# Fp32-grade gate and up projections of a SwiGLU feed-forward layer by Strassen's seven quarter products

**Trace summary.** One profiled execution on the slowest core, in us unless ns is written; L12 is line 12 of the kernel. 1 busy time (PEld: TensorE's weight loads), 2 busy tenths in 40 slices (PEclk: granted clock), 3 DMA queues, 4 the chain that ended last, 5 costly groups with the idle time before them and its releaser, 6 DMA issues.

```text
span 1240.6 us, 17118 instructions
## 1 busy us (share of the span) xinstructions
PE 1225.5 (99%) x7092; PEld 1011.8 (82%) x7092; DVE 435.7 (35%) x772; ACT 450.8 (36%) x670; POOL 588.6 (47%) x280
## 2 busy tenths in 40 slices
PE   9999999999999999999999999999999999999997
PEld 7877887888888888887777889888788888888886
DVE  5556526201011100127679845654511111010105
ACT  4176725322223221215544455542532233221111
POOL 4253444943444343545744347444684444435341
PEclk9999999999999999999999999999999999999999
DMA  7241042333332333332353333124233222324231
GB/s 253 96 142 63 11 161 69 102 102 102 102 100 74 105 122 109 102 102 65 87 125 115 98 107 95 27 69 137 67 103 102 85 92 95 102 85 136 85 102 68
DMA packets 106064, 122.96 MB, mean 99 GB/s; under 512 B 18946, under 2 KB 80580, under 8 KB 105988
## 3 DMA queue, kind: packets, MB, share of 16 engines
q1 hardware_dynamic: 98244, 118.56, 29.8%
q10 hardware_dynamic: 7744, 3.32, 1.1%
HBM read 117.93 MB, written 3.70 MB: 98 GB/s over the span
## 4 chain that ended last, share of the span: by engine, by line
PE 95%; DVE 3%; ACT 1%; issue 1%; ACTq 1%; DVEq 0%
PE bank L1671 27%; PE bank L1673 27%; PE bank L1672 27%; PE bank L2103 4%; PE bank L1702 1%; PE bank L1703 1%; PE bank L1715 1%; DVE stats L1245 1%; DVE x_tm L1243 1%; PE bank L1934 1%; PE bank L2212 1%; PE bank L2049 1%; ACTq L471 1%; ACT w_hi L817 0%; PE bank L2195 0%
## 5 line engine op out<-in xcount | busy, mean ns | idle before, releaser
L682 POOL TENSOR_TENSOR w_lo<-w_raw,w_hi 128x1024 fp32r<-128x1024 f32 (+1 forms) x200 | 470.9, 2376 | 543.2 <-ACT w_hi L817 518.3
L1671 PE MATMUL bank<-x_hi,w_hi 128*128 128x512 f32 x880 | 344.3, 391 | 0.0
L1672 PE MATMUL bank<-x_lo,w_hi 128*128 128x512 f32 x880 | 342.5, 389 | 0.0
L1673 PE MATMUL bank<-x_hi,w_lo 128*128 128x512 f32 x880 | 342.5, 389 | 0.0
L817 ACT ACTIVATE w_hi<-w_raw 128x1024 fp32r<-128x1024 f32 (+1 forms) x200 | 196.3, 1032 | 206.9 <-issue 160.3
L1671 PEld LDWEIGHTS bank<-x_hi,w_hi 128*128 128x128 f32 x880 | 165.2, 188 | 35.1 <-issue 0.8
L1673 PEld LDWEIGHTS bank<-x_hi,w_lo 128*128 128x128 f32 x880 | 165.2, 188 | 34.6
L1672 PEld LDWEIGHTS bank<-x_lo,w_hi 128*128 128x128 f32 x880 | 165.2, 188 | 33.7
L1252 DVE TENSOR_TENSOR f_ab<-bank,f_ab 128x512 f32<-128x512 f32 x44 | 30.4, 692 | 364.8 <-PE bank L1673 364.8
L1673 PE MATMUL bank<-w_hi,h_lo 128*128 128x512 f32 x352 | 136.9, 389 | 0.0
L1671 PE MATMUL bank<-w_hi,h_hi 128*128 128x512 f32 x352 | 136.9, 389 | 0.0
(11 more groups left out here) (296 smaller groups left out, 1251.9 us busy)
## 6 DMA issues: line engine op xcount, KB each, us to landing
w_raw<-ffn_w_gate_dram SPq DMA_DIRECT2D x22, 1024.0 KB, 5.1
w_raw<-ffn_w_up_dram SPq DMA_DIRECT2D x22, 1024.0 KB, 5.1
w_raw<-ffn_w_down_dram SPq DMA_DIRECT2D x20, 1024.0 KB, 5.0
w_raw<-od_w_in_dram SPq DMA_DIRECT2D x16, 1024.0 KB, 5.9
w_raw<-ev_w_in_dram SPq DMA_DIRECT2D x8, 1024.0 KB, 6.1
w_raw<-ev_w_out_dram SPq DMA_DIRECT2D x4, 1024.0 KB, 5.1
w_raw<-od_w_out_dram SPq DMA_DIRECT2D x4, 1024.0 KB, 5.1
x_fm<-x_fm_dram SPq DMA_DIRECT2D x8, 256.0 KB, 6.6
```

What stands on the lines that cost most here:

```text
L682: pool.tensor_tensor(w_lo[:, b % 2, c], w_raw[:, b % 2, c], w_hi[:, b % 2, c].bitcast(F32), ALU.subtract).then_inc(w_lo_ready, 1)
L1671: pe.matmul(out_ap, st[0], mv_[0], start=start, stop=False)
L1672: pe.matmul(out_ap, st[0], mv_[1], start=False, stop=False)
L1673: return pe.matmul(out_ap, st[1], mv_[0], start=False, stop=stop)
```

**Starting point.**

- time, median of 3: 1242.1 us (1241.82 to 1242.98)
- span of the profiled execution: 1240.6 us
- PE busy: 1225.5 us, 99%
- PEld (weight load) busy: 1011.8 us, 82%
- DVE (VectorE) busy: 435.7 us, 35%
- ACT (ScalarE) busy: 450.8 us, 36%
- POOL (GpSimd) busy: 588.6 us, 47%
- granted TensorE clock: full in all 40 slices
- the chain that ended last: PE 95%, DVE 3%, ACT 1%, issue 1%

**Computes.**

```python
def _swiglu(x, w_gate, w_up, w_down):
    return (jax.nn.silu(x @ w_gate) * (x @ w_up)) @ w_down

def reference(...):
    for layer in range(DEPTH):
        ...
        x = _layer_norm(ALPHA * x + mix, ln1_g[layer], ln1_b[layer])
        x = _layer_norm(ALPHA * x + _swiglu(x, ffn_w_gate[layer], ffn_w_up[layer], ffn_w_down[layer]),
                        ln2_g[layer], ln2_b[layer])
    return x
```

**Modification.** In each feed-forward layer the first two hidden tiles of gate and of up stay plain products, but in two halves of 256 tokens, with the activations turned by halves. The other 20 tiles go by pairs: 256 hidden features by 1024 inputs by 512 tokens are cut in halves in each direction, and the eight quarter products of gate (and of up) become seven of 128 features by 512 inputs by 256 tokens, each 12 matmuls of 256 columns. VectorE makes four sums of weight quarters for each block (S1 to S4), and once per layer the sums of activation quarters are made (T1 to T4, one of them on GpSimd). What of two products is shared is accumulated in PSUM in a chain (U: products 1, 6, 5, 3), of which ScalarE copies the states in between, and VectorE adds the rest in float32. Each quarter operand is split for itself: high by ScalarE, low by GpSimd (for S3 by VectorE), into a ring of eight places of 512 columns. The hidden tiles are kept in float32 and split during the last pair and the down projection.

```diff
@@ -170,6 +170,23 @@
...
+PRODUCTS = [("gate", 1), ("gate", 2), ("gate", 4), ("gate", 6), ("up", 1), ("gate", 7), ("gate", 5), ("up", 6),
+            ("up", 2), ("gate", 3), ("up", 5), ("up", 4), ("up", 7), ("up", 3)]
+NPROD = len(PRODUCTS)
+LEFT = {1: "W11", 2: "W12", 3: "S4", 4: "W22", 5: "S1", 6: "S2", 7: "S3"}
+RIGHT = {1: "X11", 2: "X21", 3: "X22", 4: "T4", 5: "T1", 6: "T2", 7: "T3"}
+CHAIN = {1: "U", 6: "U", 5: "U", 3: "U", 2: "Z", 4: "W", 7: "Y"}
+FIRST_LEFT = [(n, side) for n in ("gate", "up") for side in ("W11", "W21", "W12", "W22")]
+NFIRST = len(FIRST_LEFT)
+SUMS = ("S1", "S2", "S3", "S4")
+LOW_BY_VECTOR = ("S3",)
+PAIRS = list(range(2, KF, 2))
+NOPER = NFIRST + NPROD * len(PAIRS)
...
@@ -181,11 +198,17 @@
     tiles = range(NT)
     def ln(i):
-        u.extend(("xT", i, k) for k in range(KD))
+        if i % 2 == 0:
+            u.extend(("xT", i, k) for k in range(KD))
     def ffn(layer):
-        for f in range(0, KF, 2):
-            u.extend([("gate", layer, f), ("gate", layer, f + 1), ("up", layer, f), ("up", layer, f + 1)])
+        i = 2 * layer + 1
+        u.extend(("xH", i, 0, j) for j in range(4))
+        u.extend([("gate", layer, 0), ("gate", layer, 1)])
+        u.extend(("xH", i, 1, j) for j in range(4))
+        u.extend([("up", layer, 0), ("up", layer, 1)])
+        for f in PAIRS:
+            u.extend(("pr", layer, f, name, p) for name, p in PRODUCTS)
         for half in range(2):
             u.extend(("down", layer, half, t) for t in tiles)
...
@@ -390,8 +421,15 @@
         here[0] = ARENA
-        h_hi = sb("h_hi", [P, KF, SEQ], F32R)
-        h_lo = sb("h_lo", [P, KF, SEQ], F32R)
+        h_at = here[0]
+        h_raw = sb("h_raw", [P, KF, SEQ])
+        h_lo = sb("h_lo", [P, KF, SEQ], F32R, at=h_at)
+        xt_hi = sb("xt_hi", [P, 3, 4, SEQ // 2], F32R)
+        xt_lo = sb("xt_lo", [P, 3, 4, SEQ // 2], F32R)
+        w_sum = sb("w_sum", [P, 2, 4, 512])
+        u_copy = sb("u_copy", [P, 2, 2, SEQ // 2])
+        xf = sb("xf", [P, KD, SEQ], at=h_at + 6 * SEQ * 4)
+        x_sum = sb("x_sum", [P, 4, 4, SEQ // 2], at=h_at + 14 * SEQ * 4)
...
@@ -485,9 +523,116 @@
...
+        HT = SEQ // 2
+        HALVES = [slice(0, HT), slice(HT, SEQ)]
+        def operand(layer, o):
+            b0 = first_block[("gate", layer, 0)]
+            at_ = (o // 4 + w_slot(b0)) % 2, o % 4
+            if o < NFIRST:
+                name, side = FIRST_LEFT[o]
+                return b0 + (name == "up"), side, at_, (name, layer, 1)
+            i, n = divmod(o - NFIRST, NPROD)
+            name, p = PRODUCTS[n]
+            return b0 + 2 * (i + 1) + (name == "up"), LEFT[p], at_, ("pr", layer, PAIRS[i], name, p)
...
+        def place_free(e, layer, o):
+            if o >= 8:
+                full(e, operand(layer, o - 8)[3])
...
+            def operands_low(layer, o0, o1):
+                for o in range(o0, o1):
+                    if operand(layer, o)[1] in LOW_BY_VECTOR:
+                        continue
+                    hi, lo = operand_at(layer, o)
+                    operand_high(pool, layer, o)
+                    pool.tensor_tensor(lo, operand_in(layer, o), hi.bitcast(F32), ALU.subtract).then_inc(s["op_lo_pool"], 1)
+            def gate_and_up(layer):
+                operands_low(layer, 0, NFIRST)
+                pool.wait_ge(s["xh_lo"], 8 * (layer + 1))
+                pool.tensor_tensor(x_sum[:, 3, :, :], xf[:, 4:KD, HT:SEQ], xf[:, 0:4, HT:SEQ], ALU.subtract)\
+                    .then_inc(s["x3_sum"], 1)
+                operands_low(layer, NFIRST, NFIRST + 3)
+                hi, lo = xr_all("T3")
+                pool.wait_ge(s["xt_hi_ready"], 4 * layer + 3)
+                pool.tensor_tensor(lo, x_sum[:, 3, :, :], hi.bitcast(F32), ALU.subtract).then_inc(s["xt_lo_pool"], 1)
+                operands_low(layer, NFIRST + 3, NOPER)
...
+            def operand_to_high(layer, o):
+                b, side = operand(layer, o)[0:2]
+                if side[0] == "W":
+                    act.wait_ge(w_landed[b % 2], 16 * (b // 2 + b % 2))
+                else:
+                    act.wait_ge(s["sums"], sums_count(b, side))
+                if o % 4 == 0 and o < 8:
+                    b0 = first_block[("gate", layer, 0)]
+                    act.wait_ge(*block_end[b0 - 2 + o // 4])
+                    low_weights_all(act, b0 - 2 + o // 4)
+                place_free(act, layer, o)
+                act.activation(operand_at(layer, o)[0], operand_in(layer, o), ACT.Copy).then_inc(s["op_hi"], 1)
             def round_x(i):
@@ -836,8 +1031,22 @@
                         take(act.activation(f_ab[:, k % 4, :], bank(("xT", i, k))[:, :], ACT.Identity, scale=scale,
                                             bias=bias), ("xT", i, k))
-            def layer_norm(i):
-                for t in range(NT):
+            def round_half(i, hf, js):
+                gcol = 32 * ((i + 1) % 2) + 8 * ((i - 1) // 2)
+                for j in js:
+                    key = ("xH", i, hf, j)
+                    full(act, key)
+                    for k in (2 * j, 2 * j + 1):
+                        scale, bias = (lnc[:, c + k:c + k + 1] for c in (gcol, gcol + 16))
+                        src = bank(key)[:, HALVES[k % 2]]
+                        act.activation(x_hi[:, k, HALVES[hf]], src, ACT.Identity, scale=scale, bias=bias)\
+                           .then_inc(s["xh_hi"], 1)
...
+            def copy_chain(layer, f, name, p, into):
+                key = ("pr", layer, f, name, p)
+                full(act, key)
+                take(act.activation(u_copy[:, int(name == "up"), into, :], bank(key)[:, 0:HT], ACT.Copy)
+                     , key)
+            def hidden_high(layer, f):
+                h_tile_free(act, layer, f)
+                if f < 2:
+                    taken(act, ("up", layer, f))
+                else:
+                    act.wait_ge(s["h_part"], 20 * layer + f // 2 * 2)
+                    taken(act, ("pr", layer, f // 2 * 2, "up", 3))
+                act.activation(h_tile(f), h_raw[:, f, :].rearrange("p (c n) -> p c n", c=2), ACT.Copy)\
+                   .then_inc(s["h_hi_ready"], 1)
             def ffn(layer):
...
@@ -1244,16 +1563,131 @@
                 taken(dve, key)
                 dve.bn_stats(stats[:, t, half, :], cols).then_inc(s["half_stats"], 1)
-            def ffn(layer):
-                for f in range(KF):
-                    n = layer * KF + f
+            def weight_sums(b, names):
+                layer, f = blocks[b][0][1:3]
+                dve.wait_ge(w_landed[b % 2], 16 * (b // 2 + b % 2))
+                parts = {"S1": ("W21", "W22", ALU.add), "S2": ("S1", "W11", ALU.subtract),
+                         "S3": ("W11", "W21", ALU.subtract), "S4": ("W12", "S2", ALU.subtract)}
+                for name in names:
+                    if f > 2:
+                        old = [o for o in range(NOPER) if operand(layer, o)[0:2] == (b - 2, name)][0]
+                        operand_low(dve, layer, old)
+                    one, two, op = parts[name]
+                    for side in (one, two):
+                        if side[0] == "S":
+                            dve.wait_ge(s["sums"], sums_count(b, side))
+                    one, two = (in_raw(b, side) if side[0] == "W" else sum_of(b, side) for side in (one, two))
+                    dve.tensor_tensor(sum_of(b, name), one, two, op).then_inc(s["sums"], 1)
+            def operand_to_low(layer, o):
+                hi, lo = operand_at(layer, o)
+                operand_high(dve, layer, o)
+                dve.tensor_tensor(lo, operand_in(layer, o), hi.bitcast(F32), ALU.subtract).then_inc(s["op_lo_dve"], 1)
...
+            def into_ffn(layer):
+                b1 = first_block[("gate", layer, 0)] + 2
+                dve.wait_ge(s["xh_lo"], 8 * (layer + 1))
+                x11, x12, x21, x22 = (xf[:, k:k + 4, HALVES[c]] for k in (0, 4) for c in range(2))
+                done = 3 * layer
+                for n, (one, two) in enumerate(((x12, x11), (x22, x_sum[:, 0, :, :]), (x21, x_sum[:, 1, :, :]))):
+                    if n:
+                        dve.wait_ge(s["xt_sum"], done + n)
+                    dve.tensor_tensor(x_sum[:, n, :, :], one, two, ALU.subtract).then_inc(s["xt_sum"], 1)
+                weight_sums(b1, ("S1", "S2"))
+                for n, j in ((1, 2), (2, 1)):
+                    hi, lo = xr_all(("T1", "T2", "T4")[j])
+                    dve.wait_ge(s["xt_hi_ready"], 4 * layer + n)
+                    dve.tensor_tensor(lo, x_sum[:, j, :, :], hi.bitcast(F32), ALU.subtract).then_inc(s["xt_lo_dve"], 1)
...
+            def ffn(layer):
+                into_ffn(layer)
+                b0 = first_block[("gate", layer, 0)]
+                for i, f in enumerate(PAIRS):
+                    last_pair = f == PAIRS[-1]
+                    b = b0 + 2 * (i + 2)
+                    unit = {(name, p): ("pr", layer, f, name, p) for name, p in PRODUCTS}
```

(161 more changed lines are left out.)

250 lines of the change are left out of this document (219 added, 31 removed).

**Effect.** Slower: a run takes 3.4% more time than it did.

The changed kernel takes 1284.1 us (median of 4, 1283.3 to 1284.7) against 1242.3 us before (median of 4). The ratio is 1.034, with a 95% interval of 1.032 to 1.035: slower by 42 us, where 31 us faster was forecast.

A forecast was written before the change was run, and what follows sets the result against it. TensorE, 99% busy, was taken to bound the kernel, wholly in gate and up. 1242 - 36 (pairs) + 2 (plain first pairs) - 2 (turning by halves) + 5 (waits) = 1211 us, range 1201 to 1225 us.

The forecast's parts named there:

- TensorE's pace: Gate and up: a pair's 168 matmuls of 256 columns at 119 ns take 20.0 us, not 21.8; 36 us removed over 20 pairs.
- The load of VectorE: Pairs of gate and up: eight weight sums, two low parts, about seven more instructions' worth; 17 at up to 0.88 us, 15 us.
- Busy for less than 20 us, so hidden: In a pair's 20 us, GpSimd's 15.5 us, VectorE's 15 us and ScalarE's about 13 us of work all fit.
- The rival: VectorE and GpSimd slow each other: GpSimd's low part 1.9 us, a pair 23 us, about 1268 us in all; slower 0.04.
- The waits: In-order waits between engines, the first pair's start and the hidden tiles' split at down's start leak; 5 us allowed.
- The turning by halves: Between last mixer product and first gate product: hides part of 5.3 us, 1 us back per layer; plain first pairs add 2 us.

**Why the prediction was wrong.**

The main cause: VectorE became the engine that sets the time of gate and up, because VectorE instructions with both operands in SBUF are held up when GpSimd works on its low parts. A weight sum of 512 columns takes 0.68 us when GpSimd is idle and, in the pairs of hidden tiles, up to 1.79 us when it works. With GpSimd's low parts cut to a quarter of their columns, and everything else whole, the kernel took 1238.8 us instead of 1284.1 us; with VectorE's own sums cut in the same way, and GpSimd's parts whole, it took 1247.8 us. The kernel before took 1242.3 us. With either cut TensorE got through a pair of hidden tiles in 20.16 us instead of 21.96 us.

The forecast, 1211 us with a range of 1201 to 1225 us and a chance of 0.93 for faster, went through these steps.

- TensorE's pace. The forecast took 119 ns for a matmul of 256 columns and so 20.0 us for a pair of hidden tiles, against 21.8 us before. This held nearly to size: where nothing else is in the way, a pair takes 20.16 us, which is 168 matmuls of 0.12 us. So 1.6 us in each of 20 pairs were really there to be had, 32 us in all, where the forecast removed 36 us.
- The load of VectorE. This is the step that failed. The forecast priced 17 instructions' worth of work at 0.88 us or less, 15 us, and concluded that all fits into 20 us. The 0.88 us was the mean of a group in the kernel before, VectorE's split of the hidden tile, whose instances have a minimum of 691, a median of 694 and a maximum of 2084 ns. That is not a slow instruction but two kinds: 36 of the 44 lasted 0.69 us, and no GpSimd instruction ran beside them; the other 8 overlapped GpSimd's low parts and lasted 1.3 to 2.1 us. The change keeps GpSimd busy for 18.5 of 22 us, and 160 of VectorE's 200 sums and low parts meet it. In the changed kernel the eight sums took (122.7 + 70.6 + 45.4) / 160 = 1.49 us each and the two low parts 1.20 us, 14.3 us together. With the other adds and multiplies VectorE was busy for 19.8 us of a pair.
- "Busy for less than 20 us, so hidden". An engine in a loop with TensorE must also wait for it. VectorE waits a further 1.2 us per pair for a ScalarE copy of the chain. In the pair around 353 us TensorE got its bank back at 353.1 us and could end the product that is copied only at about 357.7 us; the copy stood behind two high parts in ScalarE's queue and ended at 358.9 us, and VectorE went on at 359.0 us. 19.8 us of work, this wait and the gaps between instructions make the 21.96 us that were measured for a pair, against 21.76 us before. The whole gain was gone there, and a little more.
- The rival. The forecast had named the contention as its strongest way to the other side, at 1268 us and with 0.04, but put the damage on GpSimd, at 1.9 us for a low part. GpSimd's low parts took 1.5 to 1.6 us, GpSimd had room for them, and TensorE never waited for one of them in gate and up. It was VectorE that lacked the room.
- The waits. 5 us were allowed in all. The start of the products alone cost a wait of 8.3 to 8.5 us in each layer. TensorE needed a PSUM bank whose freeing multiply stood in VectorE's queue behind sums for the turned activations and the next blocks. With that multiply moved ahead, the wait came back as one of 7.6 us for a ScalarE copy, queued behind high parts that waited for VectorE's sums; the time fell by 3 us only.
- The turning by halves. For the two plain first pairs the forecast added 2 us for their 256-column matmuls and took 2 us off for turning the tokens by halves. In layer 0 the first pair ended at 225.1 us instead of 219.8 us (198.0 + 96 x 0.227), 5.3 us later. Of this 1.3 us is the shorter matmul, 2.9 us are waits of TensorE for ScalarE and VectorE, which now split one half while TensorE wants the next, and the rest is slower matmuls behind them.

VectorE's split of the hidden tile in the kernel before, all its instances (ns, minimum/median/maximum, then the first and last start in us):

```profile
L1255 DVE TENSOR_TENSOR h_lo<-f_ab,h_hi x44: 691/694/2084, 216.2 to 1114.3; 128x512 fp32r<-128x512 f32 x44
```

So the 42 us come about, in layer 0 as the trace shows it: the down projection starts 18.6 us later (first use of `h_lo` at 456.7 instead of 438.1 us). 5.3 us of it is the first pair, 8.5 us the wait at the start of the products, 13.4 us the waits in nine pairs, 0.6 us two short waits for ScalarE's copies, and 7.0 us matmuls at half pace and the restarts behind those waits; ten pairs at 20.16 us take back 16 us. The start of down adds a wait of 1.7 us. Layer 1 repeats it: from that first use in layer 0 to the one in layer 1 it is 695.3 instead of 675.1 us, and from there to the end 130.2 instead of 127.4 us. The two first uses, in the kernel before and in the changed one:

```profile
438.06 0.39 PE L1673 MATMUL bank<-w_hi,h_lo 128*128 128x512 f32 x1
...
456.65 0.39 PE L2105 MATMUL bank<-w_hi,h_lo 128*128 128x512 f32 x1
```

The runs also show how little the idea brought in this arrangement. With GpSimd's low parts cut to a quarter, and the contention with them mostly gone, the kernel was only 0.2% faster than before. Of the 16 us that the pairs saved in layer 0, the first pair gave back 5 us, the wait at the start of the products 4.3 us and slow matmuls 1.5 us, so that down started 5.1 us earlier than before (433.0 instead of 438.1 us). Behind the pairs more was lost, 2.0 us of it from the first use of `h_lo` in layer 1 to the end (129.4 instead of 127.4 us); the rest was not taken apart.

The Trainium skill bears on the main cause, in "SBUF — State Buffer", section "Who interferes with whom": VectorE and GpSimd share one pair of SBUF ports, and a VectorE instruction with two SBUF inputs contends with a GpSimd instruction that reads SBUF. The trace agrees on who is hit: sums with two SBUF operands go from 0.68 to 1.79 us, while the multiply with one operand in PSUM stays at 424 ns. The same page of the Trainium skill says in section "SBUF: two separate sides" that whichever of the two starts first has the ports for its whole instruction, and the other waits rather than both running slower. The runs agree on the waiting: beside GpSimd's whole low parts a sum of 128 columns of two raw quarters took 1.14 us and one of 512 columns 1.53 us, against 0.28 and 0.68 us undisturbed, so both lost about 0.85 us. By that rule a sum and a low part made in turn would take 0.68 + 1.29 = 1.97 us, an estimate from the undisturbed rows; where both engines work without a pause the records show 1.74 to 1.79 us for each of the two, so they overlap by some 0.2 us.

Open: the turning by halves was not run without the products, so its 5.3 us in layer 0 are read from the trace and not isolated. Not tried was an order or a share of the work in which VectorE's sums and GpSimd's low parts do not meet.

**What to carry to other kernels.**

Before work is moved from a full TensorE to "idle" engines, price it at what it costs while the neighbour is busy: for VectorE's sums with two SBUF operands of 512 columns that was 1.5 us on average, not 0.68 us. A mean well above the minimum in a group of equal instructions (882 against 691 ns) can be a mixture, as it was here, and the share of each kind changes with the program; read minimum, median and maximum. And an engine that hands banks back to TensorE needs its work plus its own waits in the loop to fit, so 15 us of 20 can leave less room than they seem to.

**What the runs showed of the hardware.**

- A VectorE sum of 128 columns of two raw quarters took 0.28 us beside GpSimd's low parts of 128 columns and 1.14 us on average, up to 1.39 us, beside those of 512 columns, which last 1.3 us alone. In the down projection, beside GpSimd's low parts of 1024 columns (2.4 us), VectorE's low part of a hidden tile took up to 2.90 us, against 0.68 us at best. So in these runs the hold-up grew with the length of GpSimd's instruction, and VectorE's own size made little difference to it.
- TensorE's granted clock after waits. After the wait of 8.5 us matmuls of 256 columns started 0.21 us apart for the next 5 us, at the lower of the two levels (1.2 GHz). The window row has a granted clock of 0.53:

```profile
236.60:242.00 5.40, 5.32 (x26) 5.32 (x27) 5.31 (x6) 2.70 (x4) 4.32 (x3) 0.53 0.06 21
```

After the waits of 1.5 us the clock mostly stayed full (1.00 from 349 to 371 us), but once, after a wait of 1.8 us that ended at 308.6 us, it fell to the lower level (0.50 from 310 to 312 us, 0.92 on average from 305 to 327 us), and that pair took 22.6 us. The slow matmuls of layer 0's products add up to about 5 us, by the distances of their starts over 0.12 us.
